# Expert-row gathers written out on GpSimd, each reading its own column of the routed indices

## The diff under test

The copy of the indices, its buffer, the loop and two semaphores (`staged`, `granted`) go. The 128 gathers of a tile and table are written out one after the other, and each reads its index column from `expert[:, t, n]` itself. The waits for a free slot are the same, now against constants. VectorE's wait for `staged` before it overwrites the indices of layer 0 goes as well.

```diff
-        def gather_rounds(table, t, first, first_round, later, later_round, ready):
+        def gather_rows(table, t, first, first_round, later, later_round, ready):
 
             s0 = peer_rounds[0]
             peer_rounds[0] += ROUNDS
-
-            def one_round(pool, r, parity, wait_of):
-                nc.gpsimd.tensor_copy(islot[:, parity], expert[:, t, bass.ds(r * RING, RING)]).then_inc(staged, 1)
-                for j in range(RING):
-                    if j == 0:
-                        pool.wait_ge(staged, r + (s0 + 1))
-                        pool.sem_inc(granted, 1)
-                    wait_of(j)
-                    pool.sem_inc(granted, 1)
-                    nc.gpsimd.indirect_dma_start(out=ring[:, j, :], out_offset=None, in_=table,
-                                                 in_offset=bass.IndirectOffsetOnAxis(ap=islot[:, parity, j:j + 1], axis=0)
-                                                 ).then_inc(slot_in[j], 16)
 
             @block.gpsimd
             def _(pool):
                 pool.wait_ge(*ready)
-
-                def first_wait(j):
-                    if first is not None:
+                for n in range(HK):
+                    r, j = n // RING, n % RING
+                    if r:
+                        later(pool, j, r - 1 + later_round)
+                    elif first is not None:
                         first(pool, j, first_round)
-                one_round(pool, 0, 0, first_wait)
-                one_round(pool, 1, 1, lambda j: later(pool, j, later_round))
-                with pool.Fori(1, ROUNDS // 2) as i:
-                    for parity in range(2):
-                        one_round(pool, i * 2 + parity, parity,
-                                  lambda j, parity=parity: later(pool, j, i * 2 + (parity - 1 + later_round)))
+                    nc.gpsimd.indirect_dma_start(out=ring[:, j, :], out_offset=None, in_=table,
+                                                 in_offset=bass.IndirectOffsetOnAxis(ap=expert[:, t, n:n + 1], axis=0)
+                                                 ).then_inc(slot_in[j], 16)
             return s0
```

In the routing, before the indices of a tile are written:

```diff
-                if l:
-                    dve.wait_ge(staged, (ORDER.index(t) + 1) * 2 * ROUNDS)
```

More of the change, by code:

```diff
@@ L1537, in build @@
         u_used, v_used, diag_ready = sem("u_rows_used"), sem("v_rows_used"), sem("diagonals_ready")
-        staged, w_staged, granted = sem("indices_staged"), sem("weights_staged"), sem("slots_granted")
+        w_staged = sem("weights_staged")
         acc_used, w_granted = sem("v_rows_added"), sem("weights_space_granted")
@@ L1547, in build @@
         aslot = view("PEER", 2176, 2 * RING)
-        islot = view("PEER", 2208, 2 * RING).bitcast(U32).rearrange("p (s n) -> p s n", s=2)
         wslot = view("PEER", 2240, 2 * RING).rearrange("p (s n) -> p s n", s=2)
@@ L1794, in experts @@
             peer_tiles[0] += 1
-            s_u = gather_rounds(tables[0], t, v_free if k else None, ROUNDS * k - 1, u_free, ROUNDS * k, routed[l, t])
-            s_v = gather_rounds(tables[1], t, u_free, ROUNDS * (k + 1) - 1, v_free, ROUNDS * k, routed[l, t])
+            s_u = gather_rows(tables[0], t, v_free if k else None, ROUNDS * k - 1, u_free, ROUNDS * k, routed[l, t])
+            s_v = gather_rows(tables[1], t, u_free, ROUNDS * (k + 1) - 1, v_free, ROUNDS * k, routed[l, t])
             alone = object()
```

## The program it belongs to

```python
def peer(h, w_q, sub_keys, u_tab, v_tab):
    ...
    best, pos = lax.top_k(cand, PEER_TOPK)
    idx = jnp.take_along_axis(cidx, pos, axis=-1)
    gate = jax.nn.softmax(best, axis=-1)
    def chunk(args):
        xc, ic, gc = args
        a = jax.nn.gelu(jnp.einsum('td,thkd->thk', xc, jnp.take(u_tab, ic, axis=0), preferred_element_type=F32))
        return jnp.einsum('thk,thkd->td', (gc * a).astype(v_tab.dtype), jnp.take(v_tab, ic, axis=0))
    ...
```

## Baseline

| what | before |
|---|---|
| time, median of 3 runs | 6025.14 us (6024.88 to 6026.42) |
| the profiled execution's own time | 6041.13 us |
| its span | 6039.3 us |
| busy: PE / DVE / ACT / POOL | 2782.9 / 3503.2 / 654.0 / 3220.2 us |
| gathers of u rows (L1765), x1280 | 1669.6 us busy, mean 1304 ns |
| gathers of v rows (L1765), x1280 | 1375.2 us busy, mean 1074 ns |
| index copies (L1758), x320 | 175.4 us busy, mean 548 ns |
| dot products on DVE (L1807), x1280 | 1532.3 us busy, mean 1224 ns |
| gather queue (q0) | 368640 packets, 1342.34 MB, 62.7% of 16 engines' span |
| mean traffic over the span | 256 GB/s |
| chain that ended last, by engine | PE 25%, DMA 23%, DVE 19%, POOL 15%, issue 15% |

### One profiled run, no edit

The page is one execution under the profiler, slowest core; times in us unless marked ns, Lnnn a source line. Parts: engine busy times, 40 slices in busy tenths (PEclk is TensorE's granted clock), DMA queues, the critical chain, the costliest instruction groups (busy, mean ns, idle before and its releaser), DMA issues.

```text
span 6039.3 us, 37643 instructions
## 1 busy us (share of the span) xinstructions
PE 2782.9 (46%) x7984; PEld 1265.2 (21%) x7999; DVE 3503.2 (58%) x6785; ACT 654.0 (11%) x1638; POOL 3220.2 (53%) x2884
## 2 busy tenths in 40 slices
PE   7746668016147227227453788205305426306226
PEld 1433434002013112113212443102102113102002
DVE  6042431897873674664626651697893566874664
ACT  1111311001011001001000221001001101001001
POOL 0000000577776577775325640377775777777776
PEclk9768569559569659668776898658758868759669
DMA  5231011689889899989567872389888999889999
GB/s 207 77 75 49 1 42 63 222 286 332 306 308 347 254 327 345 337 317 351 216 229 264 304 256 77 116 287 321 306 303 296 328 372 358 299 302 346 343 322 332
DMA packets 462308, 1543.63 MB, mean 256 GB/s; under 512 B 48604, under 2 KB 62044, under 8 KB 457772
## 3 DMA queue, kind: packets, MB, share of 16 engines
q0 software_dynamic: 368640, 1342.34, 62.7%
q1 hardware_dynamic: 93512, 199.50, 9.6%
HBM read 1529.38 MB, written 12.29 MB: 255 GB/s over the span
## 4 chain that ended last, share of the span: by engine, by line
PE 25%; DMA 23%; DVE 19%; POOL 15%; issue 15%; ACT 1%; POOLq 1%; SPq 1%; DVEq 0%; ACTq 0%
POOL arena L1765 14%; DMA arena<-in_peer_v_dram,arena 10%; DVE arena L1807 8%; DMA arena<-in_peer_u_dram,arena 5%; PE ps L1611 4%; PE ps L1884 4%; PE ps L1885 3%; PE ps L662 3%; DMA arena<-in_ada_w_dram 2%; PE ps L772 2%; PE ps L314 2%; PE ps L811 1%; DMA arena<-in_odd_w_in_dram 1%; PE ps L1185 1%; POOL arena L1758 1%
## 5 line engine op out<-in xcount | busy, mean ns | idle before, releaser
L1765 POOL DMA_INDIRECT arena<-in_peer_u_dram,arena x1280 | 1669.6, 1304 | 733.4 <-issue 338.2
L1807 DVE CUSTOM_DVE_ANT_0 arena<-arena 128x1024 f32<-128x1024 f32 x1280 | 1532.3, 1224 | 449.1 <-DMA arena<-in_peer_u_dram,arena 369.8
L1765 POOL DMA_INDIRECT arena<-in_peer_v_dram,arena x1280 | 1375.2, 1074 | 621.7 <-issue 297.1
L1884 PE MATMUL ps<-arena 128*128 128x512 f32 x1280 | 745.7, 666 | 1601.0 <-ACT arena L1877 1135.6
L1896 DVE SCALAR_TENSOR_TENSOR arena<-arena 128x1024 f32<-128x1024 f32 x640 | 822.3, 1285 | 867.7 <-DMA arena<-in_peer_v_dram,arena 832.3
L1758 POOL COPY arena<-arena 128x8 uint32 (+1 forms) x320 | 175.4, 548 | 1450.2 <-DVE arena L1731 1448.9
L1885 PE MATMUL ps<-arena 128*128 128x512 f32 x1280 | 687.9, 620 | 0.0
L1884 PEld LDWEIGHTS ps<-arena 128*128 128x128 f32 x1280 | 208.2, 198 | 2034.1 <-DMA arena<-in_peer_v_dram,arena 741.5
L1877 ACT ACTIVATE arena<-arena 128x128 f32<-128x128 f32 x640 | 252.8, 401 | 1300.0 <-PE ps L1885 1298.9
L1885 PEld LDWEIGHTS ps<-arena 128*128 128x128 f32 x1280 | 255.3, 199 | 330.4 <-issue 330.4
L1611 PE MATMUL ps<-arena 128*128 128x512 f32 (+1 forms) x1024 | 292.0, 446 | 62.7 <-DMA arena<-in_peer_w_q_dram 62.7
(11 more groups left out here) (231 smaller groups left out, 2602.1 us busy)
## 6 DMA issues: line engine op xcount, KB each, us to landing
arena<-in_ada_w_dram SPq DMA_DIRECT2D x24, 2048.0 KB, 9.6
arena<-in_peer_w_q_dram SPq DMA_DIRECT2D x16, 2048.0 KB, 15.6
arena<-in_peer_u_dram,arena POOLq DMA_INDIRECT x1280, 6.1
arena<-in_peer_v_dram,arena POOLq DMA_INDIRECT x1280, 6.2
arena<-in_even_w_in_dram SPq DMA_DIRECT2D x8, 2048.0 KB, 17.2
arena<-mod_rows SPq DMA_DIRECT2D x8, 1536.0 KB, 7.6
arena<-in_odd_w_in_dram SPq DMA_DIRECT2D x6, 2048.0 KB, 14.3
arena<-s_in SPq DMA_DIRECT2D x4, 2048.0 KB, 12.6
```

Of the source, the lines that this page charges most:

```text
L1765: nc.gpsimd.indirect_dma_start(out=ring[:, j, :], out_offset=None, in_=table, in_offset=bass.IndirectOffsetOnAxis(ap=islot[:, parity, j:j ...
L1807: nc.vector.tensor_tensor_reduce(ring[:, j, :], ring[:, j, :], h[:, t, :], 1.0, 0.0, ALU.mult, ALU.add, kept).then_inc(u_used, 1)
L1884: nc.tensor.matmul(ps[:, BANKS], diag[:, q % DIAGS], ring[:, j, 0:512], start=False, stop=False)
```

## Timing with the edit

Faster: a run takes 3.9% less time than it did.

The changed kernel takes 5789.45 us, the median of 4 runs (5768.42 to 5807.35), against 6025.01 us (6019.14 to 6026.42) for the kernel before, which by now has four runs too: a ratio of 0.961 (0.9577 to 0.9643), some 235 us less. The forecast was 5830 us.

A forecast was written before the change was run, and what follows sets the result against it. GpSimd was taken to pace the gathers: 175 us of copies and 215 us of waits, up to 390 us, come off, but the busy DMA engines let about 190 us arrive, giving 5830 us, range 5700 to 5960 us.

The forecast's parts named there:

- the cap: In the gather stretches, DMA engines 0.90 to 0.94 busy, 1.48 us of DMA a gather: little more than half can arrive.
- The main cause: At the gathers of expert rows, GpSimd sets the pace; removing 320 copies leaves it up to 390 us less to do.
- The semaphore increment before every gather: Before each gather on GpSimd, the increment goes too; the 0.30 us gap may shrink, with no size priced.
- The term for the waits: At round edges on GpSimd, the 0.97 us wait behind each copy falls to 0.30, about 320 x 0.67 = 215 us.
- both effects: On GpSimd, stretching of gathers started while VectorE works stays; in the first stretch the gain becomes longer slot waits; neither sized.
- the first stretch: In the first gather stretch, VectorE is busy 371.58 of 450 us, so GpSimd's gain there turns into longer slot waits.
- the mixers' chains: Between the layers, the mixers' chains don't move.
- The slower side: Denser gathers delay VectorE and weight loads, and written-out code adds instruction fetches; 1% would give 6085 us; chance of slower 0.06.

## Review

### Why the prediction was right in size and wrong about the cap

**The main cause, as forecast.** GpSimd's issue of gathers sets the pace of the expert stages, and the change took an index copy and the wait behind it off GpSimd at each of 320 rounds. With the loop written out but the copies kept, the kernel was as fast as before (0.9986, 0.9968 to 1.0003), while the change gave 0.961. So the gain is that of the copies; the register loop, its branches and its register values cost at most 0.3%. The semaphore increment before every gather, which went too, cost nothing that shows: the gap between gathers is 0.30 us with and without it.

**The sum, taken off GpSimd.** The prediction took off 175 us of copies and 215 us of waits behind them, 390 us. Measured on GpSimd: 175.4 us of copies, and 230.0 us of waits less 63.8 us of new short gaps, 342 us. The term for the waits was 49 us too large, because it was carried over to all 320 rounds, and in 84 of them another wait had come last. Both halves count: with the copies issued a round ahead, so that only the wait behind them was gone, the kernel took 0.9845 of the time before (0.9795 to 0.9895), about two fifths of the change's gain.

**How much of it arrives.** The prediction let about half of its 390 us arrive (190 us); 235 of the 342 did, about 69%. That the total came out near (5830 us forecast, 5789 measured) is in part luck: too much taken off and too little of it arriving cancel in part. The step that failed is the reason for the loss: that the DMA engines, at a share of 0.90 in an early stretch and 0.94 in the last, had little room, with 1.48 us of DMA for each gather that isn't removed. The 1.48 us weren't fixed: the gather queue's 63.2% of the 5805.6 us span are 1.43 us a gather after the change, and in the changed kernel's last `v` rows, at a share of 1.03, it is 1.28 us at 410 GB/s. And the gain came where that share was highest: the last 384 gathers took 597 us at a share of 0.94 before and 526 us after, 71 of the 235 us in 15% of the gathers, and more than the 44 us that the copies and the waits, less the usual gaps, had cost GpSimd there. With rows of 2 KB the last stretch's share fell from 1.00 to 0.61, and the kernel took 0.9639 of the time before, no less than the changed one's 0.961; as its gathers also took 209 us more of GpSimd's time, this alone doesn't price the bytes. A cap of the DMA side does exist, but lower, at 1.28 us a gather. The changed kernel reaches that pace in some 380 of its gathers, where 1.28 against GpSimd's own 1.24 us is about 15 us by estimate; what holds them there wasn't separated.

**What took the rest: VectorE.** 105 of the 342 us came back in two ways. Gathers got longer by 52 us: a gather that starts while VectorE works on two SBUF operands is held until that operation's end (its rest less 129 ns, on top of 0.94 us), and 652 of the 690 us by which the changed kernel's gathers exceed 0.94 us are of this kind. And GpSimd, being earlier, waited 53 us longer for ring slots, 65 of them more on VectorE's dot products and 11 fewer on the other readers. The prediction named both effects, the first as something that merely stays and the second for the first stretch only. That they were the whole loss was missed. How they trade was tested with one operand of the dot products in PSUM: the u gathers fell from 1338 to 956 ns, but slot waits rose by 500 us, and the kernel gained only 2.0 points more (0.9406). In the u phases VectorE's 1.22 us dot products, with the routing work beside them, stand right behind GpSimd. The change took 84 us from the u phases and 135 us from the v phases; with the dot products out of the gathers' way it took even less from the u phases, 35 us, and 146 us from the v phases, as it must if VectorE limits the former.

**First stretch and mixers.** The prediction let GpSimd's gain in the first stretch turn into slot waits. Its window, 1300 to 1750 us, begins 206 us after the first gather. The 256 gathers that fill it (the first `v` rows and the second `u` rows) took 437 us before and 426 after, at a DMA share of 0.91 both times. Of 36 us taken off GpSimd there, 11 came back as slot waits, as forecast, 13 as longer gathers, and 11 arrived. The waits for the routing moved by 3.4 us, so the mixers' chains didn't move, as forecast.

**The slower side.** The prediction priced denser gathers that delay VectorE and TensorE's weight loads, and more instruction fetches, at 1%. A dot product took 1224 ns before and after and a weight load of the row sums 198 and 194 ns, a gather landed after 6.2 to 6.4 us instead of 6.1 to 6.2, and the written-out program fetched little more: the instruction queue q14 moved 0.80 MB against 0.76.

What stays open: how the 1.28 us a gather would limit the whole kernel if both VectorE and the holding were out of the way wasn't tried, and the holding by the row sums of the v phases, which also read two SBUF operands, wasn't removed (v gathers 1081 ns in the changed kernel, 1060 with one operand of the dot products in PSUM).

### What to carry to other kernels

Where one engine issues all gathers, price everything in its stream, however small: a copy of 128x8 elements took 0.55 us and left 0.90 to 0.98 us of waiting behind it where a gather takes 0.94, and feeding the gather from the source's own column removed both. To see how much of such a saving will arrive, look at the engine whose work frees the buffers and at what it does while the issuing engine starts, and not at the DMA share alone: at a share of 0.94 the last 384 gathers still got 71 us shorter, and halving the bytes gave nothing at a share of 0.9 to 1.0. Lay out the issuing engine's whole time before and after (busy, gaps, slot waits); here the six terms add up to within 1 us of the span's change.

### What the runs showed of the hardware

- A gather of 128 rows holds GpSimd for 0.93 to 0.95 us with 0.30 us before the next, whether it brings 512 or 256 KB, and whether or not a semaphore increment stands between.
- It is held by a VectorE operation with two SBUF operands that is under way when it starts: the median of 971 such gathers took the operation's rest less 129 ns longer. Under dot products with one operand in PSUM it isn't held (956 ns on average instead of 1338). The dot product itself takes the same with either (1218 and 1224 ns).
- Gathers of 4 KB rows reached 410 GB/s on one core, 1.28 us for 512 KB, in the changed kernel and in the one with an operand in PSUM; a DMA share of 0.94 left room for this. The Trainium skill (DMA: Bandwidth & Descriptors, Where 436 GB/s comes from) puts the HBM side at about 358 GB/s a core and the SBUF side at 435; the measured 410 lies between, so the first isn't a limit in these traces of a kernel on one core.
